# Decoder step with recurrence, forgetting attention and experts: queries spread in advance into rows of the prompt's keys and values, and a new order of TensorE's work

## What was changed

Each of the eight queries gets a place of its own: six in the natural rows `k_rows` and `v_rows`, which are written later, two in `qb`. So all queries are spread early, between halves of blocks 1 and 2, without waiting for keys. The natural rows are copied in once GpSimd has finished the products that read the query there, and are sent out later. The forget gate's product (`ff_mm`) comes ahead of block 0, and its small weights are loaded ahead of the blocks. The merge of `STEPS` counts the cost of the page work too, and blocks 3 to 6 are split in another way among the other steps.

```diff
-        QUARTER, TQ, SLOWER = 3.6, 38.0, 1.12
+        QUARTER, T_MM, SLOWER = 3.6, 24.0, 1.05
...
-        work(0.6, "q_nat")
-        for m in range(4):
-            work(QUARTER, "block", 1, m)
-        for m in range(4):
-            work(QUARTER, "block", 2, m)
         work(3.7, "ff_mm")
         work(0.0, "ff_a")
-        work(QUARTER, "block", 3, 0)
+        work(QUARTER, "block", 0, 0)
         work(0.0, "ff_b")
-        work(QUARTER, "block", 3, 1)
+        work(QUARTER, "block", 0, 1)
         work(0.0, "ff_c")
-        work(QUARTER, "block", 3, 2)
+        work(QUARTER, "block", 0, 2)
+        work(QUARTER, "block", 0, 3)
+        work(0.6, "q_nat")
+        EARLY = [(1.0, "seq_q", b) for b in range(2, B)] + [(0.8, "lf_nat")]
         for h in range(FH):
-            work(1.0, "lr", h)
-            if h % 2:
-                work(0.0, "lr_ev", h - 1)
-                work(0.0, "lr_ev", h)
-        work(0.8, "lf_nat")
+            EARLY.append((1.0, "lr", h))
+        work(1.0, "seq_q", 0)
+        work(1.0, "seq_q", 1)
+        for n in (1, 2):
+            for m in range(4):
+                for k in range(2):
+                    work(QUARTER / 2, "block", n, m, k)
+                    if EARLY:
+                        cost, *step = EARLY.pop(0)
+                        work(cost, *step)
+                        if step[0] == "lr":
+                            work(0.0, "lr_ev", step[1])
...
         work(0.9, "snew")
-        for q in range(6):
-            work(1.2, "natural", q)
+        work(1.2, "natural", 0)
+        HALVES = [(QUARTER / 2, "block", n, m, k) for n in range(3, 6) for m in range(4) for k in range(2)]
+        work(*HALVES.pop(0))
         work(2.6, "suffix", 0)
+        work(*HALVES.pop(0))
         work(2.6, "suffix", 1)
-        work(0.0, "outs")
+        work(1.2, "natural", 1)
...
-        PAGES, MUL = [], 5.1
-        for b in range(B):
-            if b >= 2:
-                PAGES.append((TQ + 5.5 + MUL * (4 * (b - 1) + 1.5), "seq_q", b))
+        PAGES, MUL = [], 5.15
+        T_KEYS = T_MM + 3.7 + 4 * QUARTER + 5.0
         for j in range(NCHUNK):
-            PAGES.append((TQ + 3.0 + MUL * (j + 1) + 2.5, "seq_k", j))
-        T_SOFT = TQ + 3.0 + MUL * NCHUNK + 3.0
+            PAGES.append((T_KEYS + MUL * (j + 1) + 2.5 + (8.0 if j >= 4 else 0.0), 0.0, "seq_k", j))
+        T_KEYS += 8.0
+        for q in range(2, 6):
+            PAGES.append((T_KEYS + MUL * 4 * (q + 1) + 1.0, 1.2, "natural", q))
+        PAGES.append((T_KEYS + MUL * 24 + 10.0, 0.0, "outs"))
+        T_SOFT = T_KEYS + MUL * NCHUNK + 3.0
...
         for cost, step in WORK:
             while PAGES and PAGES[0][0] <= now:
-                STEPS.append(PAGES.pop(0)[1:])
+                now += PAGES[0][1] * SLOWER
+                STEPS.append(PAGES.pop(0)[2:])
             STEPS.append(step)
             now += cost * SLOWER
...
+        NATURAL = ((FV, 0), (FV, 1), (FK, 0), (FK, 1), (FK, 2), (FV, 2), (HI, 0), (HI, 1), (HI, 2))
+        def natural_rows(q):
+            base, i = NATURAL[q]
+            return {FK: k_rows, FV: v_rows, HI: hi_rows}[base][:, i, :]
+        def query(b):
+            return natural_rows(b) if b < 6 else qb[:, b - 6, :]
...
-                    last = gp.tensor_tensor(kv, kv, qb[:, b % 2, :], ALU.mult)
+                    last = gp.tensor_tensor(kv, kv, query(b), ALU.mult)
...
+                pe.wait_ge(S("u_ready"), KC)
...
                 if b >= 2:
                     pe.wait_ge(S("qb_ok"), b - 1)
-                    pe.wait_ge(S("k_used"), 4 * (b - 1))
...
-                if b >= 2:
-                    act.wait_ge(S("k_mul"), 4 * (b - 1))
-                A(qb[:, b % 2, :], bank[Q_BANKS[b % 2]][:, :], ACT.Copy).then_inc(S("qb_ok"), 1)
+                A(query(b), bank[Q_BANKS[b % 2]][:, :], ACT.Copy).then_inc(S("qb_ok"), 1)
...
+                if q < 6:
+                    dve.wait_ge(S("k_mul"), 4 * (q + 1))
+                CP(natural_rows(q)[0:n, :], bank[at[q % 2]][0:n, :]).then_inc(S("nat_ev"), 1)
```

More of the change, by code:

```diff
@@ L168, in hybrid_layer_kernel @@
             "pool_stage": ["const_a", "const_b", "const_c", "const_d", "bup_ok", "codes_ok"],
-            "pe_stage": ["g_ready", "qnat_mm", "ff_mm", "lfn_mm", "snew_mm", "st_o", "lgT_mm", "lg_mm", "rk_mm", "tot_mm"],
+            "pe_stage": ["g_ready", "ff_mm", "qnat_mm", "lfn_mm", "snew_mm", "st_o", "lgT_mm", "lg_mm", "rk_mm", "tot_mm"],
             "act_stage": ["lb_exp", "ff_exp", "ff_ln", "snew_ok", "hf_sig", "st_o_ev", "lgT_ok", "gT_ok"],
-            "dve_stage": ["lb_in", "q_nat", "ff_na", "ff_w", "lf_one", "lfT_ok", "lf_nat", "lnew_ok", "c8_ok",
-                          "qk_new", "fkv_nat", "f_ok", "stz_zero", "tot_ok", "list_ok", "moe_done"],
+            "dve_stage": ["lb_in", "ff_na", "ff_w", "lf_one", "lfT_ok", "q_nat", "lf_nat", "lnew_ok", "c8_ok",
+                          "qk_new", "f_ok", "stz_zero", "tot_ok", "list_ok", "moe_done"],
         }
@@ L312, in work @@
             WORK.append((cost, step))
-        work(0.6, "q_nat")
-        for m in range(4):
-            work(QUARTER, "block", 1, m)
-        for m in range(4):
-            work(QUARTER, "block", 2, m)
         work(3.7, "ff_mm")
         work(0.0, "ff_a")
-        work(QUARTER, "block", 3, 0)
+        work(QUARTER, "block", 0, 0)
         work(0.0, "ff_b")
-        work(QUARTER, "block", 3, 1)
+        work(QUARTER, "block", 0, 1)
         work(0.0, "ff_c")
-        work(QUARTER, "block", 3, 2)
+        work(QUARTER, "block", 0, 2)
+        work(QUARTER, "block", 0, 3)
+        work(0.6, "q_nat")
+        EARLY = [(1.0, "seq_q", b) for b in range(2, B)] + [(0.8, "lf_nat")]
         for h in range(FH):
-            work(1.0, "lr", h)
-            if h % 2:
-                work(0.0, "lr_ev", h - 1)
-                work(0.0, "lr_ev", h)
-        work(0.8, "lf_nat")
+            EARLY.append((1.0, "lr", h))
[10 more added lines that the diff above has]
+                            work(0.0, "lr_ev", step[1])
+        assert not EARLY
         work(0.9, "snew")
-        for q in range(6):
-            work(1.2, "natural", q)
+        work(1.2, "natural", 0)
+        HALVES = [(QUARTER / 2, "block", n, m, k) for n in range(3, 6) for m in range(4) for k in range(2)]
+        work(*HALVES.pop(0))
         work(2.6, "suffix", 0)
+        work(*HALVES.pop(0))
         work(2.6, "suffix", 1)
-        work(0.0, "outs")
-        HALVES = [(QUARTER / 2, "block", n, m, k) for n in range(3, NB) for m in range(4) for k in range(2)
-                  if (n, m) not in ((3, 0), (3, 1), (3, 2))]
+        work(1.2, "natural", 1)
         FOX = []
@@ L351, in hybrid_layer_kernel @@
                     work(0.0, "gates")
[L352 to L355, removed]
             for st in piece:
@@ L358, in hybrid_layer_kernel @@
         assert not HALVES
+        work(3.0, "hi_nat")
+        HALVES = [(QUARTER / 2, "block", 6, m, k) for m in range(4) for k in range(2)]
         for p, b in zip("aabababb", (0, 2, 0, 4, 2, 6, 4, 6)):
+            work(*HALVES.pop(0))
             work(2.0 if p == "a" else 3.0, f"hgd_{p}", b)
+        work(0.0, "out_gate")
         work(0.0, "hg_l", 0)
@@ L379, in hybrid_layer_kernel @@
+        T_KEYS += 8.0
[3 more added lines that the diff above has]
+        T_SOFT = T_KEYS + MUL * NCHUNK + 3.0
         for k, name in enumerate(("soft_max", "soft_diag", "soft_exp", "soft_sum", "soft_new")):
-            PAGES.append((T_SOFT + 2.5 * k, name))
+            PAGES.append((T_SOFT + 2.5 * k, 0.5, name))
         for j in range(NCHUNK):
-            PAGES.append((T_SOFT + 14.0 + 2.5 * j, "seq_v", j))
+            PAGES.append((T_SOFT + 14.0 + 2.5 * j, 1.2, "seq_v", j))
@@ L383, in hybrid_layer_kernel @@
             if j == NCHUNK // 2 - 1:
-                PAGES.append((T_SOFT + 14.0 + 2.5 * j + 1.0, "v_out", 0))
-        PAGES.append((T_SOFT + 14.0 + 2.5 * NCHUNK + 1.0, "v_out", 1))
+                PAGES.append((T_SOFT + 14.0 + 2.5 * j + 1.0, 0.0, "v_out", 0))
+        PAGES.append((T_SOFT + 14.0 + 2.5 * NCHUNK + 1.0, 0.0, "v_out", 1))
         T_OUT = T_SOFT + 14.0 + 2.5 * NCHUNK + 2.0
-        PAGES.append((T_OUT, "v_sum"))
-        PAGES.append((T_OUT + 3.0, "norm_a", 0))
-        PAGES.append((T_OUT + 6.0, "norm_b", 0))
+        PAGES.append((T_OUT, 1.0, "v_sum"))
@@ L390, in hybrid_layer_kernel @@
+        PAGES.append((T_OUT + 3.0, 1.8, "norm_a", 0))
+        PAGES.append((T_OUT + 6.0, 0.0, "norm_b", 0))
         for m in range(KC):
-            PAGES.append((T_OUT + 22.0 + 4.0 * m, "out_mm", m))
-            PAGES.append((T_OUT + 25.0 + 4.0 * m, "out_add", m))
+            PAGES.append((T_OUT + 16.0 + 4.0 * m, 1.8, "out_mm", m))
+            PAGES.append((T_OUT + 19.0 + 4.0 * m, 0.0, "out_add", m))
         PAGES.sort(key=lambda e: e[0])
-        STEPS, now = [("block", 0, m) for m in range(4)], TQ
+        STEPS, now = [], T_MM
@@ L395, in hybrid_layer_kernel @@
         for cost, step in WORK:
```

(30 more changed lines are left out.)

## The computation

```python
def fox_decode_attn(q, k, v, logf, k_past, v_past, lf_past):
    ...
    s_past = jnp.einsum('bqhd,bkhd->bhqk', q, k_past, ...) * scale
    s_past = s_past + c_new[..., None] + suffix[:, :, None, :]
    ...
    p = jax.nn.softmax(jnp.concatenate([s_past, s_new], axis=-1), axis=-1)
    o = jnp.einsum('bhqk,bkhd->bqhd', p[..., :P].astype(v_past.dtype), v_past)
    return o + jnp.einsum('bhqk,bkhd->bqhd', p[..., P:].astype(v.dtype), v)

def hybrid_layer(h, p_emb, s0, fox_past, lw):
    u = rmsnorm(h, lw['g_mix'])
    proj = u @ lw['w_in']           # hq, hf, hi, hg, fq, fk, fv, ff
    ...
    h = h + concatenate([o_h, o_f]) @ lw['w_out']
    h = h + moe_ffn(rmsnorm(h, lw['g_mlp']), ...)
    h = h + sigmoid(h @ lw['w_ple_gate']) * (p_emb @ lw['w_ple'])
```

## Baseline

| what | before |
|---|---|
| time, median of 3 runs | 1546.62 us (1534.9 to 1547.5) |
| time of the profiled execution | 1545.81 us |
| its span in the profile | 1544.0 us |
| PE (TensorE matmul) busy | 1290.9 us (84%) |
| DVE (VectorE) busy | 450.4 us (29%) |
| ACT (ScalarE) busy | 218.0 us (14%) |
| POOL (GpSimd) busy | 196.3 us (13%) |
| chain that ended last | PE 37%, DMA 25%, SPq 23%, DVE 9%, issue 4%, ACT 2% |

### Profiler output for the unedited kernel

One profiled execution on the slowest core, in us unless ns is written; L12 is line 12 of the kernel. 1 busy time (PEld: TensorE's weight loads), 2 busy tenths in 40 slices (PEclk: granted clock), 3 DMA queues, 4 the chain that ended last, 5 costly groups with the idle time before them and its releaser, 6 DMA issues.

```text
span 1544.0 us, 17971 instructions
## 1 busy us (share of the span) xinstructions
PE 1290.9 (84%) x6461; PEld 614.6 (40%) x6461; DVE 450.4 (29%) x804; ACT 218.0 (14%) x426; POOL 196.3 (13%) x182
## 2 busy tenths in 40 slices
PE   7968685856695999989889889888888898898787
PEld 5745453422483343333233333333333333333346
DVE  2485566724346120210120112102101201211223
ACT  1121221022113011011011011011010110110111
POOL 4798581400000000000000000000000000000000
PEclk9977797578697899999999999999999999999898
DMA  9587474199613899999999999999999999999940
GB/s 324 186 296 246 147 245 153 48 349 387 264 55 122 337 418 419 414 418 419 417 417 419 420 415 418 419 417 416 418 419 416 418 419 418 416 419 417 415 174 28
DMA packets 130762, 516.63 MB, mean 335 GB/s; under 512 B 13650, under 2 KB 18563, under 8 KB 96835
## 3 DMA queue, kind: packets, MB, share of 16 engines
q1 hardware_dynamic: 120914, 501.65, 81.6%
q10 hardware_dynamic: 9664, 13.94, 2.7%
q0 software_dynamic: 144, 0.52, 0.1%
HBM read 511.54 MB, written 4.53 MB: 334 GB/s over the span
## 4 chain that ended last, share of the span: by engine, by line
PE 37%; DMA 25%; SPq 23%; DVE 9%; issue 4%; ACT 2%; DVEq 0%; ACTq 0%
DMA ring<-in_w_up_dram 24%; SPq L488 11%; SPq L492 8%; PE bank L1075 7%; PE bank L1106 6%; PE bank L686 6%; PE bank L1050 3%; SPq L456 3%; PE bank L949 2%; PE bank L1178 2%; DVE arena L1581 1%; PE bank L653 1%; PE bank L879 1%; PE bank L830 1%; PE bank L834 1%
## 5 line engine op out<-in xcount | busy, mean ns | idle before, releaser
L1075 PE MATMUL bank<-ring,proj 128*64 128x512 f32 x2112 | 491.7, 599 | 77.9 <-DMA ring<-in_w_up_dram 76.2
L1075 PEld LDWEIGHTS bank<-ring,proj 128*64 128x64 f32 x2112 | 138.1, 136 | 424.9 <-DMA ring<-in_w_up_dram 220.2
L1915 DVE TENSOR_SCALAR arena<-bank 128x512 f32<-128x512 f32 x33 | 22.8, 692 | 777.2 <-PE bank L1084 777.2
L1106 PE MATMUL bank<-ring,arena 128*64 128x512 f32 x1056 | 237.4, 602 | 6.7 <-ACT arena L1423 6.7
L619 POOL TENSOR_TENSOR ring<-ring,arena 128x512 f32<-128x512 f32 x128 | 160.1, 1291 | 53.8 <-ACT arena L1264 48.7
L1106 PEld LDWEIGHTS bank<-ring,arena 128*64 128x64 f32 x1056 | 73.7, 138 | 148.4 <-issue 139.8
L686 PE MATMUL bank<-uT,ring 128*128 128x264 f32 x448 | 116.2, 417 | 3.0 <-DVE uT L1496 3.0
L1419 ACT ACTIVATE arena<-arena 128x512 f32<-128x512 f32 x33 | 20.8, 630 | 562.7 <-DVE arena L1915 562.7
L686 PEld LDWEIGHTS bank<-uT,ring 128*128 128x128 f32 x448 | 89.1, 204 | 26.9 <-issue 11.5
L1581 DVE TENSOR_REDUCE arena<-ring 128x32 f32<-128x2048 f32 x32 | 72.3, 2276 | 21.3 <-POOL ring L619 21.1
L1050 PE MATMUL bank<-arena,proj 128*128 128x128 bf16 x816 | 60.4, 228 | 11.7 <-DVE arena L1894 11.7
(11 more groups left out here) (346 smaller groups left out, 978.9 us busy)
## 6 DMA issues: line engine op xcount, KB each, us to landing
ring<-in_w_up_dram SPq DMA_DIRECT2D x264, 1024.0 KB, 20.8
ring<-in_w_down_dram SPq DMA_DIRECT2D x132, 1024.0 KB, 23.7
ring<-in_cache_k_dram SPq DMA_DIRECT2D x128, 256.0 KB, 4.4
ring<-in_cache_v_dram SPq DMA_DIRECT2D x128, 256.0 KB, 8.1
ring<-in_w_in_dram SPq DMA_DIRECT2D x5, 2048.0 KB, 15.9
ring<-in_w_in_dram ACTq DMA_DIRECT2D x2, 2048.0 KB, 10.6
ring<-in_w_out_dram ACTq DMA_DIRECT2D x1, 4096.0 KB, 19.7
ring<-in_w_ple_gate_dram SPq DMA_DIRECT2D x2, 2048.0 KB, 10.4
```

The source lines that it names most:

```text
L1075: last = mm(bank[q][64 * hf:64 * hf + 64, :], x_slots[:, k, 64 * u:64 * u + 64], ring[:, k, q * 1024 + hf * 512:q * 1024 + hf * 512 + 512] ...
L1106: last = mm(bank[4][at:at + 64, :], hidden_T[:, (kk % 4) * P + (kk // 4) * 64:(kk % 4) * P + (kk // 4) * 64 + 64], ring[:, 8 + kk // 2, (k ...
```

## Timing with the edit

The kernel now needs 3.2% more time.

The changed kernel takes 1589.64 us (median of 4 runs, 1584.8 to 1597.21) beside 1540.76 us before: it is slower, ratio 1.0321, 95% interval 1.0245 to 1.0397. The profiled execution took 1585.74 us, its span is 1584.0 us.

The account below looks back on a forecast made before the run. Attention, to about 490 us, was taken as set by GpSimd's key products, softmax and value transfers, then expert weights streaming from DRAM; 17 us at GpSimd's end plus 13 us before the softmax gave 30 us, so 1517 us, range 1495 to 1541.

Parts of the forecast that it names:

- The waits for queries go, 28.9 us: GpSimd's key products: spreading all queries early removes three pauses of 9.3, 16.8 and 2.8 us, 28.9 us in all.
- The first product near 50 us: GpSimd's start: forget-gate product goes first, 3.7 us, and an estimated 3 us more for not following the input piecewise.
- 5 us more of page waits behind blocks 1 and 2: Key pages: spreads and forget-gate pieces stretch blocks 1 and 2, whose ring slots the keys need; 5 us allowed.
- GpSimd ends near 221 us, 17 us earlier: End of GpSimd's key products: 237.6 - 28.9 + 7 + 5 = 221 us, 17 us earlier.
- 13 us back ahead of the softmax: Between GpSimd's end and the transpose of the maxima: blocks done earlier, TensorE no longer held by keys, 13 us saved.
- Time ahead of the experts moves the end by as much: Expert weight streaming, from about 610 us, starts when attention ends, so time saved before it moves the end equally.
- The strongest way to the other side: VectorE's natural-row copies wait for products, pages come late behind blocks 1 and 2: near 1565 us; slower 0.09.

## Afterwards

### Why the prediction was wrong

The prediction said 1517 us, 30 us faster; the kernel took 1589.64 us, 49 us slower than the 1540.76 us before. Two things account for most of the loss, and both are shown by runs.

**The main cause is a hold on VectorE that lasts as long as GpSimd's products run on.** From 129 us on, while the heads of the prompt's attention ran, GpSimd in the kernel before stopped for a spread query after every 16 products. Without these stops it ran 44 products back to back, and a VectorE operation on 128 x 2 numbers, both operands on-chip in SBUF, that takes 0.17 us elsewhere was held 35.42 us, to the very end of that streak. The heads of the prompt's attention, TensorE behind them, the sums over the keys and with these the page transfers all stood still. With one wait of 0.17 us put into GpSimd's stream at this operation, and nothing else changed, the operation took 1.28 us and the kernel 1560.27 us: 29.4 us of the loss by the medians, 23.1 us between the profiled executions, are this hold and what follows from it. With GpSimd kept at most three chunks (of four products each) ahead of VectorE the hold was 11.03 us and the time 1574.2 us. With the heads' three operations of this kind moved to ScalarE the time was 1560.74 us, and a scaling of the forget gates was held 22.28 us in their place. The same move in the kernel before changed its time by 0.4% only; a scaling of the forget gates was held there for 6.50 us, until GpSimd stopped for a query, so such a stop does end a hold. A long streak is not enough for one: behind the wait of 0.17 us, 64 products ran without a gap, and the heads' scalings among them lasted at most 1.44 us. The Trainium skill, page "SBUF — State Buffer", section "Who interferes with whom", states that VectorE in its two-port modes (a scaling from SBUF to SBUF can enter one) and GpSimd exclude each other from a shared pair of ports, while a reduction on VectorE doesn't contend; the trace agrees in that sums of 2.29 us ran amid the streak at their usual length. By the same section of the Trainium skill whichever issues first gets the pair for its whole instruction and the other waits; here the wait outlasted 28 further products of GpSimd, and the measurement decides.

**The second cause is the new order at the end of the key stage.** VectorE's last sums over the keys stood behind the samples' state updates, which wait 9.8 us for a transfer even with the hold gone, so the softmax began 42 us behind GpSimd's last product, where the kernel before took 30 us. With the wait of 0.17 us, and the old order of the engines' common list put back from the projection's last block on, it began 21 us behind, and the kernel took 1546.12 us, 14 us less than with that wait alone. With the old order and without the wait, four runs lay between 1541.63 and 1575.83 us, too far apart to give the order a worth of its own.

Step by step:

- *The waits for queries go, 28.9 us.* Right: GpSimd waited for no query after the first. But the step took these pauses for pure loss, and for what sets GpSimd's pace. Such a pause can also end a hold of VectorE, as the one of 6.50 us shows; in the kernel before the longest hold was 6.58 us, up to GpSimd's last product.
- *The first product near 50 us.* Right, 50.4 us, though not term by term: the forget-gate product waited 5.9 us for the whole normalised input and took 5.2 us instead of 3.7 us, and the first block behind it ran 1.7 us shorter (14.5 instead of 16.2 us).
- *5 us more of page waits behind blocks 1 and 2.* Mis-sized: 10.59 and 9.47 us, 20.1 us where the kernel before had 5.1 us, so 15 us more.
- *GpSimd ends near 221 us, 17 us earlier.* This step failed most: it ended at 276.8 us, 39.2 us later. 48.8 us of page waits came after the hold, since VectorE was late in freeing slots. With the wait of 0.17 us it ended at 247.7 us. There it started 7.8 us later than before, waited 16.4 us more behind blocks 1 and 2, and 17.8 us for pages after 200 us, some 42 us against the 28.9 us saved. The products of those late pages began 6 to 10 us after VectorE's sums had freed their slots, so the sums, in VectorE's order, took over from the queries.
- *13 us back ahead of the softmax.* It went the other way, 42 us instead of 34 us between GpSimd's end and the transposes of the maxima, by the order of sums and state updates. No row gave the 13 us; the wait that the prediction named was 10.6 us. The prediction read the list as faster for TensorE and didn't work out where VectorE's last sums stand in it.
- *Time ahead of the experts moves the end by as much.* Right: 39.9 us at the first expert product, 40.0 us in the span.
- *The strongest way to the other side* was named as late pages and VectorE's copies of natural rows, 1565 us. The late pages were part of it; the copies had no long wait, and the hold wasn't seen.

The wait of 0.17 us and the old order together give back 43.5 of the 48.9 us (1589.64 to 1546.12 us). That kernel is still 0.3% slower than before by the ratio of the runs, 8 us by the medians of runs made side by side (1546.12 and 1538.07 us). Whether its rest is the later start, 50.6 instead of 42.8 us, and the late pages wasn't tried.

### What to carry to other kernels

A wait that looks like pure loss on one engine can be the gap in which another gets on: before taking it away, look for instructions whose length ends exactly with the other engine's streak, as the one of 6.58 us in the kernel before did. Where a trace shows GpSimd's stream holding a short VectorE operation from SBUF to SBUF, let GpSimd wait once for that operation (0.17 us was enough here), or move it to another engine, and look again: when the heads' operations went to ScalarE, the next one of this kind was held. In a list that several in-order engines share, check for each engine what now stands ahead of the step that others wait for; here sums of 2.3 us, for which the softmax waits, stood behind a transfer.

### What the runs showed of the hardware

VectorE's scalings between SBUF operands, started amid GpSimd's products (1.27 us each on average), mostly lasted between their usual length (0.17 us for 128 x 2, 0.35 us for 128 x 256) and some 1.6 us, as if let in between two products. At times they were not let in at all and lasted to the end of the streak: 6.58 us in the kernel before, 35.42, 35.43, 22.28, 11.03, 6.50 and 6.20 us in others. VectorE's timeline of the kernel before shows both kinds:

```profile
139.73 1.36 DVE L1654 TENSOR_SCALAR arena<-arena,small 128x256 f32<-128x256 f32 x1
...
231.12 6.58 DVE L1653 TENSOR_SCALAR arena<-arena,small 128x128 f32<-128x128 f32 x1
```

The second ends at 237.70 us, and GpSimd's last streak there at 237.61 us (217.99 + 19.62). What decides between the two kinds isn't shown by these runs.
